# Another order of VectorE's work in the keys' stage, and a semaphore for each eighth of the reloaded weights

**Trace summary.** The page is one execution under the profiler, slowest core; times in us unless marked ns, Lnnn a source line. Parts: engine busy times, 40 slices in busy tenths (PEclk is TensorE's granted clock), DMA queues, the critical chain, the costliest instruction groups (busy, mean ns, idle before and its releaser), DMA issues.

```text
span 3909.6 us, 105949 instructions; the slowest of 8 cores (3900.1 to 3909.6 us)
## 1 busy us (share of the span) xinstructions
PE 3309.0 (85%) x43328; PEld 2135.6 (55%) x43328; DVE 1699.5 (43%) x3851; ACT 3151.7 (81%) x3606; POOL 1748.7 (45%) x2257
## 2 busy tenths in 40 slices
PE   5579899957689988577689999999999999999986
PEld 2345555524355555344356666666666666666653
DVE  3346666525356665345334333333333333333322
ACT  4278888833488888444399999999999999999995
POOL 4736655436546654366434333243332443324412
PEclk9899999979799999799899999999999999999998
DMA  8300111033000110244100000000000000000000
GB/s 266 119 20 32 37 56 31 29 114 106 22 31 31 36 56 23 73 142 128 38 21 32 7 26 32 31 32 7 26 32 32 32 7 26 32 31 32 13 12 34
DMA packets 72758, 184.29 MB, mean 47 GB/s; under 512 B 8160, under 2 KB 24928, under 8 KB 72160
## 3 DMA queue, kind: packets, MB, share of 16 engines
q1 hardware_dynamic: 72288, 177.51, 13.9%
HBM read 124.52 MB, written 52.95 MB: 45 GB/s over the span
## 4 chain that ended last, share of the span: by engine, by line
PE 44%; ACT 22%; DVE 15%; POOL 11%; issue 5%; DMA 2%; SPq 0%; DVEq 0%; POOLq 0%; ACTq 0%
ACT R L862 21%; PE ps L742 13%; PE ps L763 10%; PE ps L708 8%; PE ps L760 8%; PE ps L717 4%; DVE mix L1077 3%; POOL sm L454 2%; DVE sv L1008 2%; DVE Osb L996 2%; DVE R L1044 1%; ACT th L872 1%; DVE R L922 1%; POOL S L471 1%; POOL S L474 1%
## 5 line engine op out<-in xcount | busy, mean ns | idle before, releaser
L862 ACT ACTIVATE R<-ps 128x1024 bf16<-128x1024 f32 x3072 | 2869.5, 1063 | 279.8 <-PE ps L742 275.7
L760 PE MATMUL ps<-VA,R 128*128 128x65 bf16 x12288 | 1413.4, 194 | 89.7 <-DVE Osb L996 87.6
L763 PE MATMUL ps<-VB,R 128*128 128x129 bf16 x12288 | 1478.1, 220 | 0.0
L760 PEld LDWEIGHTS ps<-VA,R 128*128 128x128 bf16 x12288 | 1049.3, 97 | 611.2 <-issue 505.2
L763 PEld LDWEIGHTS ps<-VB,R 128*128 128x128 bf16 x12288 | 1110.3, 97 | 109.8 <-issue 1.6
L742 PE MATMUL ps<-R,kT 64*128 64x256 bf16 x12288 | 1005.2, 273 | 83.5 <-ACT R L862 70.6
L451 POOL TENSOR_SCALAR sm<-sm 128x2 f32<-128x2 f32 (+2 forms) x384 | 82.9, 216 | 1596.4 <-DVE dsc L1105 1367.7
L742 PEld LDWEIGHTS ps<-R,kT 64*128 64x128 bf16 x12288 | 452.5, 94 | 330.8 <-issue 162.9
L708 PE MATMUL ps<-wqg_bf,hTq 128*128 128x512 bf16 x2048 | 577.9, 384 | 29.1 <-DVE sv L1008 20.2
L996 DVE COPY Osb<-ps 128x388 f32<-128x388 f32 x256 | 143.8, 562 | 680.0 <-PE ps L763 679.9
L1008 DVE COPY sv<-ps 128x512 f32<-128x512 f32 x256 | 177.1, 692 | 597.1 <-PE ps L708 585.1
(11 more groups left out here) (86 smaller groups left out, 3072.6 us busy)
## 6 DMA issues: line engine op xcount, KB each, us to landing
xr<-xs SPq DMA_DIRECT2D x96, 512.0 KB, 5.4
ys<-xr SPq DMA_DIRECT2D x64, 512.0 KB, 2.9
mix<-xs SPq DMA_DIRECT2D x32, 512.0 KB, 4.8
hsc<-hTq SPq DMA_DIRECT2D x64, 256.0 KB, 2.5
hTq<-hsc SPq DMA_DIRECT2D x64, 256.0 KB, 3.6
qbf<-rope SPq DMA_DIRECT2D x64, 128.0 KB, 2.1
VB<-wqg SPq DMA_DIRECT2D x16, 512.0 KB, 6.1
tabQ<-rope SPq DMA_DIRECT2D x64, 128.0 KB, 4.0
```

Source lines behind the costliest of these rows:

```text
L760: pe.matmul(ps[:, 3072 + qt * 65:3072 + (qt + 1) * 65], lhsT=e[:, ca:ca + 128], rhs=VA[:, tile, ua, 0:65], start=(kb == 0 and kk == 0 and ...
L763: ins = pe.matmul(ps[:, 3202 + qt * 129:3202 + (qt + 1) * 129], lhsT=e[:, cb:cb + 128], rhs=VB[:, tile, i, 0:129], start=False, stop=(kb = ...
L862: ins = act.activation(out=E[g % 4], in_=ps[:, sl * 512:sl * 512 + 1024], func=AF.Exp, scale=0.125)
```

**Old kernel.**

- time, median of 3 runs: 3907.16 us (3906.38 to 3908.16)
- the profiled execution: its own time: 3911.09 us
- its span, slowest core: 3909.6 us (cores 3900.1 to 3909.6)
- mean granted TensorE clock of the slowest core: 0.961
- busy share of the span: PE, ScalarE, VectorE, GpSimd: 85%, 81%, 43%, 45%
- busy in 1800 to 1900 us (third keys' stage): PE, ScalarE, VectorE, GpSimd: 76.29, 35.00, 51.60, 61.28 us
- granted clock in that stretch: 0.93

**Task.**

```python
h = rmsnorm(x, g_norm)                        # x: tokens x 1024
proj = h @ w_in
qa, ka, va, ga, qb, kb, vb, gb = split(proj)  # ka, va: 128 wide; kb, vb: 512 wide
ka = axial_rope(rmsnorm(ka), row, col)        # "small keys": 2 heads of 64
kb = rope(kb, pos)                            # "large keys": 8 heads of 64
oa = gqa_attention(axial_rope(rmsnorm(qa), row, col), ka, va) * silu(ga)
ob = rmsnorm(diff_attention(rope(qb, pos), kb, vb, lam)) * (1 - lam_init) * silu(gb)
y  = rmsnorm(x + concat(oa, ob) @ w_out)
```

**Patch.** VectorE's order in the keys' stage was, for tile T: scaling of the input of T+2, copy of the transposed keys of T-2, small keys of T, large keys of T. It becomes: small keys of T, scaling of the input of T+2, large keys of T, copy of the transposed keys of T-1. Each of the eight transfers that bring the weights back has a semaphore of its own, and TensorE waits for each eighth ahead of the matmul that reads it, in the first product of the first tile.

```diff
-    d_wr = sem("d_wkv_back")
+    d_wr = [sem("d_wkv_back%d" % i) for i in range(8)]
...
                 for k in range(8):
-                    sp.dma_start(out=wkv[:, k, :], in_=wsc[:, k, :]).then_inc(d_wr, 16)
+                    sp.dma_start(out=wkv[:, k, :], in_=wsc[:, k, :]).then_inc(d_wr[k], 16)
...
-                if T == 0:
-                    if sq.idx:
-                        pe.wait_ge(d_wr, 16 * 8 * sq.idx)
-                    else:
-                        pe.wait_ge(v_wk, 4)
-                        pe.wait_ge(a_wk, 4)
+                if T == 0 and sq.idx == 0:
+                    pe.wait_ge(v_wk, 4)
+                    pe.wait_ge(a_wk, 4)
...
                 for k in range(8):
+                    if T == 0 and sq.idx:
+                        pe.wait_ge(d_wr[k], 16 * sq.idx)
                     ins = pe.matmul(ps[:, (2 + T % 2) * 512:(2 + T % 2) * 512 + 256], lhsT=x[:, k, :],
...
             for T in range(sq.nt):
+                keys_a(sq, T)
                 if T + 2 < sq.nt:
                     h_scale(sq, T + 2)
-                if T >= 2:
-                    keys_copy(sq, T - 2)
-                keys_a(sq, T)
                 keys_b(sq, T)
-            for T in range(max(0, sq.nt - 2), sq.nt):
-                keys_copy(sq, T)
+                if T >= 1:
+                    keys_copy(sq, T - 1)
+            keys_copy(sq, sq.nt - 1)
```

**Effect.** Faster: a run takes 1.7% less time than it did.

| | before | after |
|---|---|---|
| time | 3907.3 us | 3841.3 us (3840.26 and 3842.31) |
| ratio, 95% interval | | 0.9831 (0.9807 to 0.9855) |
| profiled execution: own time, span | 3911.09, 3909.6 us | 3842.31, 3840.8 us |
| one tile in the later keys' stages | 7.20 us | 5.82 us |
| first to last input scaling, first stage | 111.2 us | 105.2 us |

The kernel is faster by 66 us, 1.7%. Four of the six runs of the changed kernel had one of the chip's two dies at a lower clock (3975 to 4141 us); they, and such runs of every other kernel, are left out of all times and ratios. Between first and last scaling the three stages lost 6.0, 19.4 and 39.4 us, 64.8 us together, of the 68.8 us by which the spans of the two profiled executions differ, so nearly the whole gain lies there. Attention is as before: its exponentials took 2869.5 us of ScalarE before and 2867.0 us after.

What follows compares the result with a forecast made beforehand. Bounds after the change: GpSimd 5.31 and TensorE 5.21 us per tile, taken as 5.7 for lower-clock stretches. Savings of 66 us, 11 us and under 1 us twice, summed as 78 us, gave 3829 us, range 3808 to 3858.

Steps and rivals of the forecast that it cites:

- the ring: Later keys' stages: scaling waited 3.27 us for GpSimd's factor, GpSimd 1.88 us for small keys' sums; 7.20 us per tile.
- slow stretches of TensorE's clock: Later keys' stages: one tile in about five has lower-clock products, 3.24 instead of 1.89 us, no longer hidden by waiting.
- The main cause: Later keys' stages: VectorE places scaling and copy ahead of the small keys' sums, about 1.4 us that the change removes.
- The next bound: Later keys' stages: GpSimd's own work, 5.31 us per tile, and TensorE's, 5.21 us at full clock; pace taken as 5.7.
- The later stages: The two later keys' stages, 48 tiles: 1.5 us less on about 44 tiles, 66 us.
- The first stage: First keys' stage, where GpSimd also scales output weights and weight loads fill DMA queues: 0.8 us on 14 tiles, 11 us.
- The reload in eighths: Weights' return, two times: first product's early matmuls run before the last piece lands, under 1 us each time.
- The counter-case: VectorE's copy waits for transposes behind TensorE's third product: 7.5 us per tile, 0.3 more on 64 tiles, 3926 us; slower 0.04.

**Why the prediction was right on the ring and too high on the gain.**

The forecast was 3829 us, 78 us less; measured were 3841 us, 66 us less, inside the range of 3808 to 3858. The mechanism of the gain was right. That the forecast pace of 5.7 us per tile came so near the measured 5.82 is partly luck: it added 0.4 us for slow stretches of TensorE's clock, which did not come, and left out 0.5 us on GpSimd, which did.

**The main cause was forecast and is shown.** VectorE scaled the input and copied transposed keys before it made the sums of the small keys. The scaling waited for a factor that GpSimd computes only after the previous tile's keys, and GpSimd could not start the next keys without the sums. This closed ring paced every engine at 7.20 us per tile, though none was full. VectorE before, right behind a scaling: the copy, the square of the small keys, their sums; then GpSimd's step on one column, with which the next factor begins:

```profile
1841.36 0.49 DVE L976 COPY kT<-ps 128x640 bf16<-128x640 bf16 x1
1841.89 0.29 DVE L934 TENSOR_TENSOR t<-t 128x128 f32<-128x128 f32 x1
1842.21 0.29 DVE L936 TENSOR_REDUCE sm<-t 128x2 f32<-128x128 f32 x1
```

```profile
1846.62 0.19 POOL L451 TENSOR_SCALAR sm<-sm 128x1 f32<-128x1 f32 x1
```

With the small keys put ahead of the scaling, the copy keeping its lag of two tiles and the weights' eight semaphores in place, a tile took 5.70 us and the kernel 3838.0 us beside 3910.9: all of the gain. With the copy moved alone a tile took 6.68 us, less by the copy's own 0.52 us, and the kernel 3886.3 us.

**The next bound was named, but sized wrong.** The prediction had GpSimd's 5.31 us of work per tile and put the pace at 5.7 us because TensorE's stretches at the lower clock would no longer hide. Measured: 5.82 us per tile, and GpSimd sets it: it has no idle time between its instructions. With 1.9 us of its instructions left out, the pace fell to 5.18 us, that of TensorE without waits, and the kernel to 3803.8 us. The step that failed is the clock. In ten stretches of 20 us of the third stage before, the granted clock was below full in five (0.96 to 0.83, between the 2.4 and the 1.2 GHz level); in eight such stretches after it was 1.00 in every one, and over 1700 to 1800 us it was 1.00 on all eight cores, against 0.93 to 0.97 before. TensorE was busy 78.7 of 100 us before and 89.7 after. With the copy moved alone, at 78.1 of 100 us, the clock was 1.00 too, so the busy share alone does not explain it; why the dips went away stays open.

**What filled the gap instead was contention of VectorE and GpSimd.** GpSimd's work of 5.31 us, with 0.08 us to the next tile, is 5.39. The step on two columns that opens a tile's keys took 0.22 us before and 0.51 after, since it now starts beside the scaling: it ran from 1800.36 to 1800.87, and the scaling ended at 1800.82. It took 0.51 us in each of the 40 tiles of the later stages in which it began during the scaling, and 0.22 in every steady tile before. The step on one column went from 0.19 to 0.32 us, ending 0.05 us behind VectorE's products of the small keys; with the copy kept behind the scaling it was over before they began, took 0.19 us again, and a tile took 0.12 us less. These two make up the 0.42 us between 5.39 and 5.81. VectorE pays as well: its square of the small keys took 0.29 us before and 0.68 beside GpSimd's addition, at no cost, since the sums are ready 2 us before GpSimd takes them up. The Trainium skill, in "SBUF — State Buffer", section "Who interferes with whom", says that the two engines share a pair of ports in that memory, that a VectorE instruction in a mode that uses both ports, which a scaling can enter, holds the pair against GpSimd for the whole instruction if it issues first, and that a VectorE instruction with both inputs in that memory contends with a GpSimd instruction that reads it. The traces agree where VectorE's scaling was first, and for the two inputs: the GpSimd step ends 0.05 us behind the scaling, and the square, begun 0.19 us into GpSimd's addition, ends 0.15 us behind it. Where GpSimd was first, they differ from what the Trainium skill says there, that the other is blocked for the whole instruction: a scaling begun 0.19 us into GpSimd's conversion of 2.78 us took 1.38 us instead of 0.75, and was over before it. Which mode the scaling runs in, no run here shows.

**The sum was mis-sized in three terms.** The later stages: 1.5 us on 44 tiles, 66 us, was forecast; measured were about 54 us on the 38 steady intervals between scalings (7.20 us before, with a few pairs of 7.56 and 7.04, and 5.82 after) and some 5 us at the stages' starts, 58.8 us. The first stage: 11 us forecast, 6.0 measured. There GpSimd also converts output weights, 2.78 us on every second tile; the scaling beside it takes 1.38 instead of 0.91 us; two tiles took 15.4 us before and 14.1 to 14.4 after. And the new order costs something at the start: the third tile's scaling now stands behind the first tile's small keys, so the second interval took 6.0 us instead of 2.0, and the first four together 27.8 instead of 25.6. The reload in eighths: under 1 us each was forecast. With the single wait put back, the second product came 2.6 us later after the first transfer's issue in both stages, and the last scaling 1.6 us later in one and 0.9 in the other, 2.5 us together in one profiled execution of each kernel. That kernel took 3842.1 us, ratio 0.9825 against 0.9831: the times cannot resolve an effect of this size.

**The counter-case did not come.** VectorE's copy now waits behind TensorE's third product, and a longer ring through it was given 4% and 3926 us. With GpSimd full, the transposes were done before VectorE came to the copy: the transposes ended at 1800.46, and the copy ran at 1802.18 with no idle time ahead.

**What to carry to other kernels.**

When several engines keep the same period and none is full, look for a ring, a closed circle of waits: an in-order engine that waits for a late input while behind that wait stands the work its supplier needs next. Put the supplier's input first; here moving the copy out of the ring gave only its own length, 0.52 us per tile, and opening the ring gave everything down to the fullest engine, 7.20 to 5.82 us. Size that engine's bound with its instructions as they run beside their new neighbours: here two steps grew by 0.42 us per tile.

**What the runs showed of the hardware.**

- A GpSimd step of two elements per partition took 0.22 us when begun during VectorE's products of the small keys and 0.51 us when begun during VectorE's scaling of 1024 elements; it ended 0.05 us after the scaling.
- The scaling itself took 0.90 to 0.91 us wherever it began 0.1 us into GpSimd's table step of 0.46 us, in the steady tiles before and after alike, 1.38 us beside GpSimd's conversion of output weights, and 0.75 us in most tiles with neither beside it.
- VectorE's multiplication of 128 elements by themselves took 0.29 us alone and 0.68 us beside a GpSimd addition; its reduction of the same size stayed at 0.28 to 0.29 us.
- TensorE's clock dips in the steady stages disappeared with a tile of 5.82 us, and already with one of 6.68 us (78.1 of 100 us busy), while at 7.20 us and 78.7 of 100 us busy they were there. In a dip a large-key product took 3.12 us instead of 1.89, and that counts as busy, so the busy shares of the three are not quite alike.
